# Scale and shift of the spatial unit's norm moved from the tokens to the spatial matmul's evacuation

## The diff under test

The scale `ln_g` is loaded as a column (128 channels by 4 groups) instead of a broadcast row, and is applied as the per-partition scalar of the operation that evacuates the spatial matmul, where channels are partitions. The shift `ln_b` is mixed by the spatial weights once, in a new step `wb` of four f32 matmuls, and added to the bias tile. An f32 copy of the transposed weights (`wsF`) is made for this. GpSimd's two operations of `zn2` are gone; VectorE's normalisation writes the bf16 tile `vn` itself, and waits from slot 1 on for the spatial matmuls of the slot before.

```diff
--- before.py
+++ after.py
@@ -54,7 +54,7 @@
 
 HALVES = ("k", "v", "q", "a", "g", "p")
 EVAC_ACT = ("q", "zv", "zu")
-COST = {"k": 4, "v": 4, "q": 4, "a": 4, "g": 4, "p": 4, "zv": 8, "zu": 8, "s": 1, "fin": 1, "mf": 4, "mt": 2, "pad": 8, "ws": 1,
+COST = {"k": 4, "v": 4, "q": 4, "a": 4, "g": 4, "p": 4, "zv": 8, "zu": 8, "s": 1, "fin": 1, "mf": 4, "mt": 2, "pad": 8, "ws": 1, "wb": 1,
         "d0": 8, "d1": 8, "d2": 6}
 PARTS = (0, 1, 2, 5, 3, 4)
 
@@ -154,7 +154,7 @@
     for h in range(4):
         out += kk(1, 1, h)
     out += [("kst", 1, 1)] + [("zv", 0, tb) for tb in range(4)] + [("zu", 0, g) for g in range(4)]
-    out += [("ql", 0), ("ring",), ("lam",), ("ws",), ("lam2",)]
+    out += [("ql", 0), ("ring",), ("lam",), ("ws",), ("wb",), ("lam2",)]
     for tb in range(4):
         out += vv(1, 1, tb) + x_steps(1, 0, 2 * tb, 2 * tb + 2) + zn1[tb:tb + 1]
     out += [("vst", 1, 1)]
@@ -395,7 +395,7 @@
     w_in = din("w_in", [10 * 128, 2048])
     lam4 = din("lam4", [4, 64])
     subln_g = din("subln_g", [1, 128])
-    sgu_g = din("sgu_ln_g", [1, 512])
+    sgu_g = din("sgu_ln_g", [128, 4])
     sgu_b = din("sgu_ln_b", [1, 512])
     w_sp = din("w_spatial", [4, 128, 128])
     b_sp = din("b_spatial", [4, 128])
@@ -438,7 +438,8 @@
         ones_t = T("ones_t", [128, 128], F32)
         wsT = T("wsT", [128, 4, 128], BF16)
         S = T("S", [128, 2048], F32)
-        sgg, sgb = S[:, 0:512], S[:, 512:1024]
+        sgb, wsF = S[:, 512:1024], S[:, 1536:2048]
+        sgg = T("sgg", [128, 4], F32)
         bsb = S[:, 1024:1536].rearrange("p (g t) -> p g t", g=4)
         hT2 = S[:, :].bitcast(BF16).rearrange("p (k n) -> p k n", k=8)
         subg = T("subg", [128, 128], F32)
@@ -525,7 +526,8 @@
         x_mod = sem("x_mod")
         kst_d, vst_d = [sem("kst_d%d" % t) for t in range(2)], [sem("vst_d%d" % t) for t in range(2)]
         qst_d, gost_d = sem("qst_d"), sem("gost_d")
-        z_var, z_rs, z_nrm, vn_rdy, go_rdy = sem("z_var"), sem("z_rs"), sem("z_nrm"), sem("vn_rdy"), sem("go_rdy")
+        z_var, z_rs, vn_rdy, go_rdy = sem("z_var"), sem("z_rs"), sem("vn_rdy"), sem("go_rdy")
+        ws_copied = sem("ws_copied")
         kr_ld, vr_ld = [sem("kr_ld%d" % i) for i in range(NR)], [sem("vr_ld%d" % i) for i in range(NR)]
         q_ld = [sem("q_ld%d" % i) for i in range(2)]
         s_rdy, p_rdy, pv_done, o_free = sem("s_rdy"), sem("p_rdy"), sem("pv_done"), sem("o_free")
@@ -621,7 +623,7 @@
                 e.dma_start(out=wspt, in_=w_sp.rearrange("g t s -> t g s")).then_inc(ld_wsp, 16)
                 e.dma_start(out=pbias[:, :], in_=pbias_d).then_inc(ld_pbias, 16)
                 e.dma_start(out=subg[:, :], in_=bcast(subln_g)).then_inc(ld_subg, 16)
-                e.dma_start(out=sgg, in_=bcast(sgu_g)).then_inc(ld_sg, 16)
+                e.dma_start(out=sgg[:, :], in_=sgu_g).then_inc(ld_sg, 16)
                 e.dma_start(out=sgb, in_=bcast(sgu_b)).then_inc(ld_sg, 16)
                 e.dma_start(out=S[:, 1024:1536], in_=bcast(b_sp)).then_inc(ld_sg, 16)
 
@@ -835,6 +837,12 @@
                     e.wait_ge(ws_masked, 1)
                     for g in range(4):
                         ins = e.transpose(out=bk[:, g * 128:(g + 1) * 128], in_=wspt[:, g, :], identity=ident[:, :])
+                elif kind == "wb":
+                    e.wait_ge(ld_sg, 48)
+                    e.wait_ge(ws_copied, 1)
+                    for g in range(4):
+                        gs_ = slice(g * 128, (g + 1) * 128)
+                        ins = e.matmul(out=bk[:, gs_], lhsT=sgb[:, gs_], rhs=wsF[:, gs_], start=True, stop=True)
                 elif kind == "mt":
                     e.wait_ge(mod_acc, step[1] + 1)
                     for kc in range(8):
@@ -1076,7 +1084,11 @@
                     e.wait_ge(ld_sg, 48)
                 elif kind == "ws":
                     group_done(e, key)
+                    e.tensor_copy(out=wsF, in_=ps[BANK[key]]).then_inc(ws_copied, 1)
                     e.tensor_copy(out=wsT[:, :, :].rearrange("p g t -> p (g t)"), in_=ps[BANK[key]]).then_inc(fev_d, 1)
+                elif kind == "wb":
+                    group_done(e, key)
+                    e.tensor_tensor(out=S[:, 1024:1536], in0=ps[BANK[key]], in1=S[:, 1024:1536], op=ALU.add).then_inc(fev_d, 1)
                 elif kind == "lam2":
                     e.wait_ge(ld_pbias, 16)
                     e.tensor_copy(out=allB[:, :], in_=pbias[:, 0:1].to_broadcast([128, 128])).then_inc(all_rdy, 1)
@@ -1131,15 +1143,20 @@
                     e.wait_ge(z_rs, 4 * j + tb + 1)
                     seq.link(e.scalar_tensor_tensor(out=nmr4, in0=mv[:, :, 0], scalar=-1.0, in1=rstd4, op0=ALU.mult, op1=ALU.mult))
                     seq.settle(e)
+                    if j > 0:
+                        group_done(e, ("s", j - 1, 3))
                     for g in range(4):
-                        ins = e.tensor_scalar(out=gv[tb][:, g * 128:(g + 1) * 128], in0=gv[tb][:, g * 128:(g + 1) * 128],
+                        ins = e.tensor_scalar(out=vn[:, tb, g * 128:(g + 1) * 128], in0=gv[tb][:, g * 128:(g + 1) * 128],
                                               scalar1=rstd4[:, g:g + 1], scalar2=nmr4[:, g:g + 1], op0=ALU.mult, op1=ALU.add)
-                    ins.then_inc(z_nrm, 1)
+                    ins.then_inc(vn_rdy, 1)
                 elif kind == "s":
                     j, g = step[1:]
                     group_done(e, key)
-                    e.tensor_tensor(out=gv[g].rearrange("p (t n) -> p t n", t=4), in0=ps[BANK[key]].rearrange("p (t n) -> p t n", t=4),
-                                    in1=bsb[:, g:g + 1, :].to_broadcast([128, 4, 128]), op=ALU.add).then_inc(fev_d, 1)
+                    if (j, g) == (0, 0):
+                        evacuated(e, ("wb",))
+                    e.scalar_tensor_tensor(out=gv[g].rearrange("p (t n) -> p t n", t=4), in0=ps[BANK[key]].rearrange("p (t n) -> p t n", t=4),
+                                           scalar=sgg[:, g:g + 1], in1=bsb[:, g:g + 1, :].to_broadcast([128, 4, 128]),
+                                           op0=ALU.mult, op1=ALU.add).then_inc(fev_d, 1)
                     evacuated(e, key)
                     evacuated(e, ("zu", j, g))
                     if g == 0:
@@ -1290,7 +1307,6 @@
                         ins = e.affine_select(out=wspt[:, g, :], in_=wspt[:, g, :], pattern=[[-1, 128]], compare_op=ALU.is_ge,
                                               fill=0.0, base=0, channel_multiplier=1)
                     ins.then_inc(ws_masked, 1)
-                    e.wait_ge(ld_sg, 48)
                 elif kind == "cast":
                     dst, src, at, n = casts[step[1]]
                     e.dma_start(out=dst[:, at:at + n], in_=src[:, at:at + n]).then_inc(w_cast, 16)
@@ -1317,14 +1333,6 @@
                     j, tb = step[1:]
                     e.wait_ge(z_var, 4 * j + tb + 1)
                     e.tensor_tensor(out=lnsm[:, tb, 0:4], in0=lnsm[:, tb, 0:4], in1=nhalf, op=ALU.pow).then_inc(z_rs, 1)
-                elif kind == "zn2":
-                    j, tb = step[1:]
-                    e.wait_ge(z_nrm, 4 * j + tb + 1)
-                    seq.link(e.tensor_tensor(out=gv[tb], in0=gv[tb], in1=sgg, op=ALU.mult))
-                    seq.settle(e)
-                    if j > 0:
-                        group_done(e, ("s", j - 1, 3))
-                    e.tensor_tensor(out=vn[:, tb, :], in0=gv[tb], in1=sgb, op=ALU.add).then_inc(vn_rdy, 1)
                 elif kind == "epd":
                     j, h, half = step[1:]
                     e.wait_ge(rms_ss, 8 * j + 2 * h + half + 1)
@@ -1394,7 +1402,7 @@
     shared = {
         "w_ada": chunks_of(sq("w_ada")), "b_ada": sq("b_ada").reshape(1, -1), "w_in": halves_of(tiles_of(sq("w_in"), 512)),
         "lam4": np.ascontiguousarray(np.stack([sq("lambda_q1"), sq("lambda_k1"), sq("lambda_q2"), sq("lambda_k2")], 0)),
-        "subln_g": sq("subln_g").reshape(1, -1), "sgu_ln_g": sq("sgu_ln_g").reshape(1, -1),
+        "subln_g": sq("subln_g").reshape(1, -1), "sgu_ln_g": np.ascontiguousarray(sq("sgu_ln_g").reshape(4, 128).T),
         "sgu_ln_b": sq("sgu_ln_b").reshape(1, -1), "w_spatial": sq("w_spatial"), "b_spatial": sq("b_spatial"),
         "w_out": tiles_of(sq("w_out"), 512), "ln1_g": sq("ln1_g").reshape(1, -1), "ln1_b": sq("ln1_b").reshape(1, -1),
         "w_gate": tiles_of(sq("w_gate"), 512), "w_up": tiles_of(sq("w_up"), 512), "w_down": tiles_of(sq("w_down"), 512),
```

## What the kernel has to compute

```python
def layer_norm(x, g, b):
    ...
    y = (xf - mu) * lax.rsqrt(var + LN_EPS)
    return (y * g.astype(jnp.float32) + b.astype(jnp.float32)).astype(x.dtype)

def spatial_gating(u, v, ln_g, ln_b, w_s, b_s):
    b, s, g, ch = v.shape
    v = layer_norm(v, ln_g.reshape(g, ch), ln_b.reshape(g, ch))
    vc = v.reshape(b, s // CHUNK, CHUNK, g, ch)
    causal = jnp.tril(jnp.ones((CHUNK, CHUNK), dtype=w_s.dtype))
    w = w_s * causal[None]                                          # (G,T,T), t reads s<=t
    gate = jnp.einsum('gts,bnsgc->bntgc', w, vc) + b_s.T[None, None, :, :, None]
    return u * gate.reshape(b, s, g, ch)

def reference(...):
    h = modulate(x, sh1, sc1)
    proj = h @ w_in[l]                                        # q, k, v of the attention, and z
    a = diff_attention(q, k, v_a, lam)                        # causal, 4 heads of two maps
    a = rms_norm(a, subln_g[l]) * (1.0 - lam_init)
    z = jax.nn.gelu(z)
    u, vs = jnp.split(z, 2, axis=-1)                          # each (B, S, 4 groups, 128 channels)
    g_out = spatial_gating(u, vs, sgu_ln_g[l], sgu_ln_b[l], w_spatial[l], b_spatial[l])
    mixed = jnp.concatenate([a, g_out], axis=-1) @ w_out[l]
    x = layer_norm(DEEPNORM_ALPHA * x + (1.0 + g1)[:, None, :] * mixed, ln1_g[l], ln1_b[l])
    h = modulate(x, sh2, sc2)
    f = (jax.nn.silu(h @ w_gate[l]) * (h @ w_up[l])) @ w_down[l]
    return layer_norm(DEEPNORM_ALPHA * x + (1.0 + g2)[:, None, :] * f, ln2_g[l], ln2_b[l])
```

## The kernel as it stood

| what | value |
|---|---|
| time, median of 3 executions | 2534.77 us (2526.47 to 2537.95) |
| the profiled execution: its time | 2530.69 us |
| its span, slowest core | 2529.1 us |
| spans of the 8 cores | 2502.8 to 2529.1 us |
| TensorE matmul busy | 2344.1 us (93%) |
| VectorE busy | 1366.3 us (54%) |
| ScalarE busy | 1264.2 us (50%) |
| GpSimd busy | 448.6 us (18%) |
| chain that ended last | PE 77%, DVE 10%, DMA 6%, issue 4%, ACT 2% |

### One profiled run, no edit

How to read it: one execution, slowest core, us unless ns; L and a number is a source line. 1 busy time by engine, 2 the same in 40 slices (tenths; PEclk the granted TensorE clock), 3 DMA queues, 4 the chain that set the end, 5 groups by cost and what they waited for, 6 DMA issues and landing times.

```text
span 2529.1 us, 55791 instructions; the slowest of 8 cores (2502.8 to 2529.1 us)
## 1 busy us (share of the span) xinstructions
PE 2344.1 (93%) x20148; PEld 1307.7 (52%) x20148; DVE 1366.3 (54%) x2670; ACT 1264.2 (50%) x1417; POOL 448.6 (18%) x379
## 2 busy tenths in 40 slices
PE   3678899999997799999999999999999999999897
PEld 2234455555554455555555555555555555555343
DVE  5276785775567434544555364445536444454765
ACT  1324455556564465456556555555655565455010
POOL 0032231331322121013002101200210130013040
PEclk9899999999999899999999999999999999999999
DMA  9956989989537844565564665556464656446552
GB/s 281 262 153 151 216 203 228 227 207 211 174 113 258 173 144 162 164 205 167 183 211 147 237 162 196 179 187 189 162 226 152 191 174 213 146 167 190 153 179 102
DMA packets 201427, 470.88 MB, mean 186 GB/s; under 512 B 51014, under 2 KB 72134, under 8 KB 181452
## 3 DMA queue, kind: packets, MB, share of 16 engines
q1 hardware_dynamic: 117644, 287.31, 36.7%
q10 hardware_dynamic: 73728, 135.30, 18.3%
q0 software_dynamic: 9792, 44.70, 8.0%
HBM read 432.11 MB, written 65.54 MB: 197 GB/s over the span
## 4 chain that ended last, share of the span: by engine, by line
PE 77%; DVE 10%; DMA 6%; issue 4%; ACT 2%; SPq 1%; DVEq 0%; ACTq 0%; POOL 0%; POOLq 0%
PE pst L911 24%; PE pst L798 19%; PE pst L922 10%; PE pst L779 10%; PE pst L900 3%; DMA R<-w_in 3%; PE pst L850 2%; PE pst L878 2%; PE pst L857 2%; PE pst L871 2%; PE pst L864 1%; DMA Kr<-KTs 1%; ACT PT L968 1%; PE pst L770 1%; DMA S<-R 1%
## 5 line engine op out<-in xcount | busy, mean ns | idle before, releaser
L968 ACT ACTIVATE PT<-pst 128x1024 bf16<-128x1024 f32 x1088 | 1053.0, 1021 | 711.7 <-PE pst L779 710.7
L911 PE MATMUL pst<-S,R 128*128 128x512 bf16 x2816 | 651.1, 380 | 16.4 <-DMA S<-R 12.5
L798 PE MATMUL pst<-Vr,PT 128*128 128x129 bf16 x8448 | 578.8, 221 | 31.4 <-DVE Ocp L1154 20.5
L798 PEld LDWEIGHTS pst<-Vr,PT 128*128 128x128 bf16 x8448 | 484.9, 98 | 148.1 <-issue 147.9
L911 PEld LDWEIGHTS pst<-S,R 128*128 128x128 bf16 x2816 | 264.8, 98 | 293.4 <-issue 22.5
L779 PE MATMUL pst<-QT,Kr 64*128 64x256 bf16 x4352 | 336.3, 273 | 8.8 <-ACT PT L968 7.7
L922 PE MATMUL pst<-R 128*128 128x512 bf16 x1408 | 323.3, 380 | 5.4 <-DMA R<-wd_b 3.4
L1243 DVE SCALAR_TENSOR_TENSOR R<-R,pst 128x512 f32<-128x512 f32 x176 | 120.9, 687 | 314.2 <-ACT R L1022 313.6
L779 PEld LDWEIGHTS pst<-QT,Kr 64*128 64x128 bf16 x4352 | 167.9, 94 | 231.2 <-issue 210.4
L1022 ACT ACTIVATE R<-pst 128x512 f32<-128x512 f32 x176 | 105.1, 597 | 268.8 <-PE pst L911 262.8
L1251 DVE SCALAR_TENSOR_TENSOR R<-R,pst 128x512 bf16<-128x512 f32 x176 | 121.0, 687 | 193.8 <-PE pst L911 192.5
(11 more groups left out here) (115 smaller groups left out, 1946.9 us busy)
## 6 DMA issues: line engine op xcount, KB each, us to landing
Vr<-Vs ACTq DMA_DIRECT2D x256, 260.0 KB, 5.0
Kr<-KTs ACTq DMA_DIRECT2D x256, 256.0 KB, 4.6
R<-wg_b SPq DMA_DIRECT2D x40, 1024.0 KB, 6.0
R<-wu_b SPq DMA_DIRECT2D x40, 1024.0 KB, 7.0
R<-xT SPq DMA_DIRECT2D x128, 256.0 KB, 10.9
R<-wd_b SPq DMA_DIRECT2D x32, 1024.0 KB, 6.9
R<-w_ada SPq DMA_DIRECT2D x40, 512.0 KB, 14.7
R<-wo_b SPq DMA_DIRECT2D x16, 1024.0 KB, 7.1
```

What stands on the lines that cost most here:

```text
L798: ins = e.matmul(out=Oacc(m, tb), lhsT=PT[n % 2][:, pair, m, t, tb * 128:(tb + 1) * 128], rhs=Vr[r][:, (starts[pair] + t) % 8, 0:129], sta ...
L911: ins = e.matmul(out=bk, lhsT=tile_of(wk, j, fg)[:, kc, fl * 128:(fl + 1) * 128], rhs=hT2[:, kc, :], start=(kc == 0), stop=(kc == 7))
L968: e.activation(out=dst, in_=src, func=AF.Exp, scale=0.125).then_inc(p_rdy, 1)
```

## Forecast, written ahead of the run

TensorE was taken to bound the kernel, busy for 2344.1 of 2529.1 us. From 2534.8 us, less 5 us of VectorE relief and plus 1 us of additions, it forecast about 2531 us, with a range of 2520 to 2541 us.

## Measured

The kernel needs nearly the same time, 0.32% more.

The change made the kernel slower by a third of a per cent. Its median is 2544.43 us over 15 executions (lowest 2539.72) against 2537.95 us over 15 executions of the kernel before; the ratio is 1.0032, with a 95% interval of 1.0018 to 1.0045. The prediction was 2531 us, a gain of 0.2%, with a range of 2520 to 2541 us.

The account below looks back on a forecast made before the run.

Parts of the forecast that it names:

- The step that failed: Removing 83.4 us of GpSimd work brings nothing as such, since no listed TensorE wait names its two lines.
- VectorE's relief: VectorE time the change may bring in the normalisation, if GpSimd's traffic is what slows it in three stretches.
- 14 us of excess: Sixteen normalisations take 10.33, 6.64 and 10.24 us beside GpSimd's work, against 4.46 us spread out: 5.9 + 2.2 + 5.8.
- The worth of that relief: 3 to 5 us from the first stretch, where VectorE releases TensorE (137 to 180 us), up to 1 us from the others.
- The additions: Four small f32 matmuls, an f32 copy and one addition, the latter two about 0.69 us each, once; at most 1 us shows.
- a hole of 3.71 us: The time in which VectorE waits for ScalarE; the added operations were to fall into it.
- evacuation of the spatial matmul: Was to keep its inputs and its size, and was left at its 0.69 us.
- The way to the other side: VectorE stalls in its own order, delaying evacuations: 1 us in each of eight slots, 2 us at the start; 2545 us.
- the starting value: The 2534.8 us from which the forecast's gain and cost were added up.

Follow-up runs that it names:

- five kernels with the change's body: The change, and it with the hold put back, four conversions late, unread GpSimd work in slots 0 to 6, or in all: ratios 1.0032, 0.9998, 1.0010, 1.0005, 0.9994.
- three built on the kernel before: The kernel before, and it with GpSimd's norm work behind its transfers, or with two kinds of transfer moved ahead: ratios 1, 1.0068, 1.0005.

## Afterwards

### Why the prediction was wrong

**The main cause.** The change took two operations for each token block from GpSimd (a multiply and an add of 128x512). They were a brake, in two ways. They stood ahead of DMA issues in GpSimd's own order and waited for VectorE, so they held back V stores and the conversions of weights from f32 to bf16 in HBM, most of them 1 MB; and they slowed VectorE, whose progress releases loads of tokens and modulation weights. With both gone, transfers that had been spread out bunch. Attention reads its keys and values through a ring of buffers in SBUF. Around the key and value projections between the attention of slot 2 and that of slot 3 (one core, 535 to 580 us) the loads of this ring took 18.9 us (keys) and 24.4 us (values) in the median instead of 8.5 and 11.0 us, and over the whole span TensorE waited 18.2 us for the ring instead of 3.2 us, in the mean of the cores. The first slots, up to the end of slot 1's attention, won 5.9 us; slot 2 and the stretch of projections behind it lost 11.3 us.

With GpSimd's operations put back on tiles that nobody reads, in all eight slots, the ratio went from 1.0032 (1.0018 to 1.0045) to 0.9994 (0.9974 to 1.0014) and the ring waits to 5.5 us. With only the hold put back (a wait and three tiny GpSimd operations) the ratio was 0.9998 and the ring waits 10.2 us. With the first conversion issued as soon as in the change, but the V store only in part and VectorE slowed as before, nothing was lost (1.0005, 4.3 us). In these runs TensorE waited for the ring in the stretch only with both the hold and VectorE's contention gone; that both are needed was not tested with GpSimd's whole order moved.

**What bounds the kernel.** The prediction said that TensorE bounds it and that the norm lies beside it. That is right, and it is why a loss could come only through something that TensorE waits for.

**The step that failed.** It said that no wait of TensorE names GpSimd's two lines, "so that sum as such brings nothing". It put the removal of 83 us of GpSimd work at nothing because nobody waited for it. The list of waits tells what an operation releases. It doesn't tell what stands behind the operation in its engine's order. Here that was a weight conversion of 1 MB and the store of V, and GpSimd's timeline shows both as its own instructions: counted from the K store ahead of them, the conversion went out at 5.2 us before and at 0.7 us after the change, and the V store at 20.3 and at 12.1 us (one core). What the term was worth is the ring waits above, 15 us more in the mean of the cores. With four of these conversions moved to a quieter slot, the stretch that had grown from 24.4 to 30.3 us took 23.0 us and the ring's loads landed in 4.2 and 5.7 us.

**VectorE's relief.** The prediction named 14 us of excess in the normalisation and asked whether GpSimd's traffic made it. It did: the sixteen normalisations of a slot take about 4.46 us now in the windows where they took 10.33, 6.64 and 10.24 us, and with unread GpSimd operations of the old size in all eight slots they take 9.95, 6.31 and 9.33 us again. But the relief was larger than that excess: VectorE is busy for 40 us less, since the modulation sums (mean 1409 to 1279 ns) and the operations on the attention results (572 and 596 to 425 ns) had suffered too. With the unread operations VectorE is busy for 1360.6 us again on the slowest core, against 1366.3 us before and 1325.9 us with the change. In the kernel before, over its eight cores, the 153 normalisations of 128x128 that ran beside one of the two GpSimd operations took 1297 ns in the median and up to 1735 ns, and the other 871 took at most 350 ns. The Trainium skill's page "SBUF — State Buffer", section "SBUF: two separate sides", says that VectorE and GpSimd share one pair of ports as an exclusive lock: a GpSimd operation, or a VectorE operation in a two-port mode or with two inputs in SBUF, whichever starts first, has it for the whole instruction. The trace agrees in kind: the longest normalisation is 1.39 us longer than the usual 0.34 us, about the length of one such GpSimd operation (1.27 to 1.33 us in the mean).

**The worth of that relief.** It was put at 3 to 5 us in the first slots and up to 1 us elsewhere. The first slots gave 5.9 us, of which 3.7 us stayed with the hold alone put back, and the unread work took all of them back (201.9 us against 202.2 before). This term was about right. What it left out is that a faster VectorE also releases loads sooner.

**The additions.** They were to fall into a hole of 3.71 us and show at most 1 us. VectorE still idles 1.79 us behind them, TensorE's f32 matmuls take 1.13 us, and the time up to the first attention result did not rise (156.8 to 154.2 us; 154.7 us with the unread work). One reading was off: the evacuation of the spatial matmul was said to keep its inputs, and it gained the scale column. Left at 0.69 us, it takes 0.749 us (median), 32 times 0.06 us, about 2 us of VectorE in all.

**The way to the other side.** It was to be a VectorE that stalls on the spatial matmuls of the slot before. No such wait is in VectorE's list after the change; what stands ahead of the new normalisation is VectorE's own operation, at most 0.5 us each. The price named for it, 2545 us, was close to the 2544 us measured by luck, for a reason that did not occur.

**The range.** Its upper end, 2541 us, was 3.4 us short. Nearly as much of that lies in the starting value: the prediction added up from 2534.8 us, the median of three executions, and over 15 the kernel before took 2537.95 us. From there the change brought 6.5 us more, where 4 us less were forecast. The bunching of transfers hits some cores and spares others (the stretch took 23.1 us on two and 36.5 us on another), and the metric takes the slowest of eight.

**What stays open.** In the profiles the mean core lost 8.9 us, and 6.2 us of loss lie in slot 4, where the first feed-forward matmuls wait for the transposed tokens. In all five kernels with the change's body the waits for them are longer, 7.1, 6.0, 9.4, 8.3 and 7.8 us in the mean against 2.8, 2.7 and 3.8 us in the three built on the kernel before, and slot 4 is some 3 to 8 us longer. Unread GpSimd work in the last slot did not take it away. The four transposing loads of that slot are issued within 1.3 us of where they were, but take 13.5 to 14.8 us to land in the mean with the change's body and 9.6 to 10.3 us without it. Why they land later was not found. One thing that the five share and no run varied is the new tile for the scale column, allocated ahead of most other tiles, whose places in SBUF it may shift; that this matters is not shown. The longer waits may be a part of why the versions with the brake put back do no better than the kernel before.

### What to carry to other kernels

Before work is taken from an engine that also issues DMAs, look in its timeline at what stands behind that work: an operation that no one waits for may be what spaces out large transfers. Where an engine is freed, ask which transfers start sooner and whether a load on the critical path shares the DMA engines with them; if so, give the freed transfers a place of their own, away from it. With a metric that takes the slowest core, count a wait that hits only some cores by its worst core.

### What the runs showed of the hardware

- The same 256 KB load took 4.2 us in the median with no conversion beside it and 18.9 us with the conversions bunched, while the core's DMA engines moved about the same in the mean (199 and 203 GB/s on core 1 between 535 and 580 us). The conversions are issued by GpSimd and the loads by ScalarE. The Trainium skill's page "DMA: Bandwidth & Descriptors", section "Issuing engines are not separate DMA queues", says that DMAs of all engines run on the same 16 DMA engines and interleave; the trace agrees, by these 4.2 and 18.9 us.
- A VectorE normalisation of 128x128 in SBUF took 1297 ns in the median beside a GpSimd multiply or add of 128x512 f32, and at most 350 ns without one (before the change, eight cores). VectorE's copies of the value projection from PSUM (128x512) were not stretched: the 140 that ran beside such a GpSimd operation took 676 to 693 ns, the others 671 to 694 ns.
- The evacuation of the spatial matmul took 682 to 692 ns as TENSOR_TENSOR (one core) and 744 to 752 ns as SCALAR_TENSOR_TENSOR with a scale column. None of them ran beside the two GpSimd operations, so they say nothing of the contention.
